# First projection on float32r halves, attention scores in two products, Fourier rows in nine equal tiles

## The edit

Stage A keeps the weights, scaled by the gain, as two float32r tensors, `wh` (rounded) and `wl` (the rest), and the transposed rows as `uh` and `ul` in the same way; each product becomes three. The weights come by blocks of 128 rows through two buffers, `late`, whose space later holds the output tiles. ScalarE now copies all of the transposed rows, VectorE subtracts. The first tile goes over the blocks outside and the column groups inside. Several scratch tensors share space, and the rotation uses two scratch products for four.

Stage C holds the keys twice, in partitions 0 to 63 and 64 to 127, and the queries as rounded part above and rest below, so that one product of 128 rows gives what two of 65 gave; the row maximum stays in the other product. The queries are loaded three times for once.

Stage B contracts nine tiles of 115 rows (the last of 113).

```diff
@@ first projection
-        w = st.sb("w", [P, KD, W1])
+        wh = st.sb("wh", [P, KD, W1], F32R)
+        wl = st.sb("wl", [P, KD, W1], F32R)
+        late = st.sb("late", [P, 2, W1])
...
-                for g in order:
-                    c0, width = cols[g]
-                    sp.dma_start(w[:, :, c0:c0 + width], w_dram[:, :, c0:c0 + width]).then_inc(w_loaded[g], 16)
+                for kd in range(KD):
+                    if kd >= 2:
+                        sp.wait_ge(wl_ready, kd - 1)
+                    sp.dma_start(late[:, kd % 2], d["w_in"][0, kd * P:(kd + 1) * P]).then_inc(w_loaded[kd % 2], 16)
...
+                def weights():
+                    for kd in range(KD):
+                        act.wait_ge(w_loaded[kd % 2], 16 * (kd // 2) + 16)
+                        nc.scalar.mul(wh[:, kd], late[:, kd % 2], gain[:, kd:kd + 1]).then_inc(wh_ready, 1)
...
-                    nc.scalar.copy(uT[:, k, KD // 2:KD], psT[:, KD // 2:KD]).then_inc(uT_a, 1)
+                    nc.scalar.copy(uh[:, k], psT[:]).then_inc(uh_ready, 1)
...
+                def products(g, k, kd):
+                    c0, width = cols[g]
+                    out, at = psG[g][:, 0:width], slice(c0, c0 + width)
+                    nc.tensor.matmul(out, uh[:, k, kd], wh[:, kd, at], start=(kd == 0), stop=False)
+                    nc.tensor.matmul(out, uh[:, k, kd], wl[:, kd, at], start=False, stop=False)
+                    return nc.tensor.matmul(out, ul[:, k, kd], wh[:, kd, at], start=False, stop=(kd == KD - 1))
...
-                    nc.vector.tensor_copy(uT[:, k, 0:KD // 2], psT[:, 0:KD // 2]).then_inc(uT_v, 1)
+                    dve.wait_ge(uh_ready, n + 1)
+                    nc.vector.tensor_tensor(ul[:, k], psT[:], uh[:, k], ALU.subtract).then_inc(ul_ready, 1)
@@ Fourier branch
+    JR = -(-(LF + 1) // JT)
+    LAST = LF + 1 - (JT - 1) * JR
...
-                    n = P if j < JT - 1 else LAST
+                    n = JR if j < JT - 1 else LAST
@@ first attention
-                        pool.dma_start(qa[0:HD, k], d["hT"][0:NQ * HD, bass.ds(at, P)].rearrange("(h c) s -> c h s", c=HD)).then_inc(q_loaded[k], 16)
+                        q = d["hT"][0:NQ * HD, bass.ds(at, P)].rearrange("(h c) s -> c h s", c=HD)
+                        for half in range(2):
+                            pool.dma_start(qq[half * HD:(half + 1) * HD, k], q).then_inc(q_loaded[k], 16)
+                        pool.dma_start(qa[0:HD, k], q).then_inc(q_loaded[k], 16)
...
+                    nc.vector.tensor_copy(qs[:, k], qq[:, k]).then_inc(qs_ready, 1)
+                    nc.vector.tensor_copy(qh[:, k], qa[:, k]).then_inc(qs_ready, 1)
+                    dve.wait_ge(qs_ready, 2 * n + 2)
+                    nc.vector.tensor_tensor(qs[HD:2 * HD, k], qq[HD:2 * HD, k], qs[HD:2 * HD, k], ALU.subtract).then_inc(q_ready, 1)
...
-                    nc.tensor.matmul(psS[slot][0:rows], kh[:, g, keys], high, start=True, stop=False)
-                    nc.tensor.matmul(psS[slot][0:rows], kh[:, g, keys], low, start=False, stop=False)
+                    nc.tensor.matmul(psS[slot][0:rows], kh[:, g, keys], both, start=True, stop=False)
                     nc.tensor.matmul(psS[slot][0:rows], kl[:, g, keys], high, start=False, stop=True).then_inc(s_done, 1)
```

More of the change, by code:

```diff
@@ L123, in stage_project1 @@
         x = st.sb("x", [P, 2, D])
-        sq = st.sb("sq", [P, D])
         stat = st.sb("stat", [P, 2, 4])
         u = st.sb("u", [P, 2, D])
-        uT = st.sb("uT", [P, 2, KD, P])
+        uh = st.sb("uh", [P, 2, KD, P], F32R)
+        ul = st.sb("ul", [P, 2, KD, P], F32R)
         hsq = st.sb("hsq", [P, NH, HD])
@@ L130, in stage_project1 @@
         hn = st.sb("hn", [P, NH, HD])
[L131 to L137, removed]
+        rt = st.sb("rt", [P, 2, NH, HD // 2])
+        hr = hsq
+        gs = late[:, 0, 0:4 * FW].rearrange("p (k c) -> p k c", k=2)
+        v = late[:, 0, 4 * FW:W1].rearrange("p (k c) -> p k c", k=2)
+        fin = late[:, 1, 0:2 * FW].rearrange("p (k c) -> p k c", k=2)
+        hT = late[:, 1, 2 * FW:W1].rearrange("p (k j c) -> p k j c", k=2, j=NH // 2)
         psT = st.ps("psT", [P, KD, P])
@@ L143, in stage_project1 @@
         order = (Q, KV, FIN, FG, AG)
-        w_loaded = [st.sem(f"w_loaded{g}") for g in range(5)]
+        w_loaded = [st.sem(f"w_loaded{k}") for k in range(2)]
         c_loaded = st.sem("c_loaded")
-        w_scaled = st.sem("w_scaled")
+        wh_ready = st.sem("wh_ready")
+        wl_ready = st.sem("wl_ready")
         eps_set = st.sem("eps_set")
@@ L156, in stage_project1 @@
         t_done = st.sem("t_done")
-        uT_a = st.sem("uT_a")
-        uT_v = st.sem("uT_v")
+        uh_ready = st.sem("uh_ready")
+        ul_ready = st.sem("ul_ready")
         g_done = [st.sem(f"g_done{g}") for g in range(5)]
@@ L242, in _ @@
                 act.wait_ge(eps_set, 1)
+                act.wait_ge(c_loaded, 64)
                 def stats(n, k, m):
                     act.wait_ge(x_loaded[k], 16 * m)
[L247 removed]
+                    act.wait_ge(u_free, n + 1)
+                    chain.link(nc.scalar.activation(u[:, k], x[:, k], ACT.Square, accum_out=stat[:, k, 0:1]))
                     chain.link(nc.scalar.activation(stat[:, k, 1:2], stat[:, k, 0:1], ACT.Ln, scale=1.0 / D, bias=eps[:, 0:1]))
                     nc.scalar.activation(stat[:, k, 2:3], stat[:, k, 1:2], ACT.Exp, scale=-0.5).then_inc(r_ready, 1)
+                def weights():
+                    for kd in range(KD):
+                        act.wait_ge(w_loaded[kd % 2], 16 * (kd // 2) + 16)
+                        nc.scalar.mul(wh[:, kd], late[:, kd % 2], gain[:, kd:kd + 1]).then_inc(wh_ready, 1)
                 def turned(n, k):
                     act.wait_ge(t_done, n + 1)
[L254 removed]
+                    nc.scalar.copy(uh[:, k], psT[:]).then_inc(uh_ready, 1)
                 def tile(n, k, m, m_next, meta):
@@ L269, in tile @@
                     act.wait_ge(hss_ready, n + 1)
-                    chain.link(nc.scalar.activation(hstat[:, 1], hstat[:, 0], ACT.Ln, scale=1.0 / HD, bias=eps[:, 0:1]))
-                    nc.scalar.activation(hstat[:, 2], hstat[:, 1], ACT.Exp, scale=-0.5).then_inc(hr_stat, 1)
+                    own = slice(NQ if meta else 0, NH)
+                    chain.link(nc.scalar.activation(hstat[:, 1, own], hstat[:, 0, own], ACT.Ln, scale=1.0 / HD, bias=eps[:, 0:1]))
+                    nc.scalar.activation(hstat[:, 2, own], hstat[:, 1, own], ACT.Exp, scale=-0.5).then_inc(hr_stat, 1)
                     act.wait_ge(g_done[FIN], n + 1)
@@ L276, in tile @@
                         turned(n + 1, 1 - k)
+                        act.wait_ge(g_stored[k], 16 * m)
                         act.wait_ge(g_done[FG], n + 1)
-                        act.wait_ge(ge_used, n + 1)
-                        nc.scalar.activation(ge[:, 0], psG[FG][:], ACT.Exp, scale=-1.0).then_inc(ge_ready, 1)
+                        nc.scalar.activation(gs[:, k, 0:FW], psG[FG][:], ACT.Exp, scale=-1.0).then_inc(ge_ready, 1)
                         act.wait_ge(g_done[AG], n + 1)
-                        nc.scalar.activation(ge[:, 1], psG[AG][:], ACT.Exp, scale=-1.0).then_inc(ge_ready, 1)
+                        nc.scalar.activation(gs[:, k, FW:2 * FW], psG[AG][:], ACT.Exp, scale=-1.0).then_inc(ge_ready, 1)
                 stats(0, 0, 1)
                 turned(0, 0)
+                weights()
                 with act.Fori(0, NT // 2) as i:
@@ L321, in turn @@
                     pe.sem_inc(u_free, 1)
-                def tile(n, k, meta=False, first=False):
[L324 to L330, removed]
-                        for kd in range(KD):
[L332 to L336, removed]
+                def products(g, k, kd):
[4 more added lines that the diff above has]
+                    return nc.tensor.matmul(out, ul[:, k, kd], wh[:, kd, at], start=False, stop=(kd == KD - 1))
@@ new lines, in tile @@
+                def tile(n, k, meta=False, first=False):
+                    pe.wait_ge(uh_ready, n + 1)
+                    pe.wait_ge(ul_ready, n + 1)
+                    if first:
+                        for g in order:
+                            pe.wait_ge(g_free[g], n + 1)
+                        for kd in range(KD):
+                            pe.wait_ge(wh_ready, kd + 1)
+                            pe.wait_ge(wl_ready, kd + 1)
+                            for g in order:
+                                m = products(g, k, kd)
+                                if kd == KD - 1:
+                                    m.then_inc(g_done[g], 1)
+                        turn(n + 1, 1 - k)
+                    else:
+                        for g in (KV, FIN) if meta else order:
+                            pe.wait_ge(g_free[g], n + 1)
+                            for kd in range(KD):
+                                m = products(g, k, kd)
+                            m.then_inc(g_done[g], 1)
+                            if g == FIN and not meta:
```

(74 more changed lines are left out.)

11 lines of the change are left out of this document (2 added, 9 removed).

## The program it belongs to

```python
h = jnp.concatenate([meta, x], axis=1)                  # 16 + 2048 rows of 1024
u = rmsnorm(h, norm_g[i])
proj = jnp.einsum('bld,de->ble', u, w_in[i])            # 2304 columns
f_in, f_gate, q, k, v, a_gate = jnp.split(proj, SPLIT_POINTS, axis=-1)
f_out = fourier_branch(f_in, w_fmix[i], b_fmix[i]) * jax.nn.silu(f_gate)
a_out = attention_branch(q, k, v, q_norm_g[i], k_norm_g[i], cos, sin, n_tok) * jax.nn.silu(a_gate)
```

## Baseline

| | before |
|---|---|
| median of 3 runs | 5686.05 us (5685.67 to 5692.78) |
| profiled execution | 5685.27 us, span 5683.7 us |
| granted TensorE clock, mean of the span | 0.845 |
| TensorE matmul busy | 4678.9 us (82%) |
| VectorE busy | 2531.1 us (45%) |
| ScalarE busy | 1768.2 us (31%) |
| HBM traffic | 102 GB/s over the span |

### One profiled run, no edit

One profiled execution on the slowest core, in us unless ns is written; L12 is line 12 of the kernel. 1 busy time (PEld: TensorE's weight loads), 2 busy tenths in 40 slices (PEclk: granted clock), 3 DMA queues, 4 the chain that ended last, 5 costly groups with the idle time before them and its releaser, 6 DMA issues. The chain is left out here.

```text
span 5683.7 us, 59198 instructions
## 1 busy us (share of the span) xinstructions
PE 4678.9 (82%) x18917; PEld 3133.4 (55%) x18917; DVE 2531.1 (45%) x4012; ACT 1768.2 (31%) x3681; POOL 903.0 (16%) x941
## 2 busy tenths in 40 slices
PE   7999899799999778976456999834468769999688
PEld 4554233366666667864004666534457647777476
DVE  4444677655555321013894544435532512222255
ACT  1111000377777322223103544412222112121255
POOL 0000200000000110000001221136610043333110
PEclk9999778799999888888556777866689579999799
DMA  3111300100000442124302101022234169999632
GB/s 112 55 51 48 92 30 18 26 10 9 11 11 9 154 139 80 62 65 109 82 11 64 37 22 22 8 78 70 74 132 154 55 261 369 365 367 366 241 117 98
DMA packets 246967, 580.09 MB, mean 102 GB/s; under 512 B 64595, under 2 KB 127257, under 8 KB 219085
## 3 DMA queue, kind: packets, MB, share of 16 engines
q1 hardware_dynamic: 198697, 311.96, 17.4%
q0 software_dynamic: 48176, 267.01, 12.9%
HBM read 449.31 MB, written 132.19 MB: 102 GB/s over the span
## 5 line engine op out<-in xcount | busy, mean ns | idle before, releaser
L970 DVE TENSOR_TENSOR C_el<-C_e,C_eh 128x512 fp32r<-128x512 f32 (+1 forms) x544 | 374.5, 691 | 367.7 <-ACT C_eh L1002 367.7
L332 PE MATMUL A_psG<-A_w,A_uT 128*128 128x512 f32 (+1 forms) x1312 | 517.6, 554 | 14.4 <-DVE A_w L372 6.4
L1001 ACT ACTIVATE C_e<-C_psS 128x512 f32<-128x512 f32 (+1 forms) x544 | 325.5, 598 | 243.6 <-PE C_psS L1022 243.6
L332 PEld LDWEIGHTS A_psG<-A_w,A_uT 128*128 128x128 f32 x1312 | 249.8, 192 | 260.9 <-issue 252.8
L620 DVE TENSOR_REDUCE B_mx<-B_ps 128x1 f32<-128x1024 f32 x256 | 310.4, 1223 | 122.6 <-PE B_ps L711 112.8
L1002 ACT ACTIVATE C_eh<-C_psS 128x512 fp32r<-128x512 f32 (+1 forms) x544 | 322.3, 592 | 0.0
L811 PE MATMUL M_ps<-M_kb,M_qb 96*128 96x512 bf16 (+2 forms) x320 | 147.2, 555 | 148.7 <-DVE M_mx L837 78.9
L2937 DVE COPY X_xT<-X_psT 128x512 f32<-128x512 f32 x64 | 44.3, 692 | 488.2 <-PE X_psT L2835 488.2
L1020 PE MATMUL C_psS<-C_qh,C_kh 65*128 65x512 f32 (+1 forms) x544 | 222.2, 409 | 37.9 <-DVE C_ql L949 31.1
L2846 PE MATMUL X_psG<-X_wg,X_xT 128*128 128x256 f32 x1024 | 233.5, 381 | 5.1 <-DMA X_wu<-in_w_up_e,X_ix 4.9
L1205 PE MATMUL O_psH<-O_wh,O_mh 128*128 128x512 f32 x512 | 206.9, 404 | 30.2 <-DVE O_ml L1241 30.2
(11 more groups left out here) (500 smaller groups left out, 9869.7 us busy)
## 6 DMA issues: line engine op xcount, KB each, us to landing
y<-X_y SPq DMA_DIRECT2D x64, 512.0 KB, 4.6
L_xs<-xm SPq DMA_DIRECT2D x64, 256.0 KB, 3.7
A_x<-in_x SPq DMA_DIRECT2D x16, 512.0 KB
A_w<-in_w_in SPq DMA_DIRECT2D x4, 2048.0 KB, 17.3
gates<-A_gs SPq DMA_DIRECT2D x16, 512.0 KB, 2.7
O_mixed<-attn SPq DMA_DIRECT2D x32, 256.0 KB, 3.8
O_gt<-gates SPq DMA_DIRECT2D x16, 512.0 KB, 4.6
O_rs<-in_x SPq DMA_DIRECT2D x16, 512.0 KB, 3.5
```

The lines of the kernel that those rows point to most:

```text
L332: m = nc.tensor.matmul(psG[g][:, 0:width], uT[:, k, kd], w[:, kd, c0:c0 + width], start=(kd == 0), stop=(kd == KD - 1))
L970: nc.vector.tensor_tensor(el[0:rows, slot], e[0:rows, slot], eh[0:rows, slot], ALU.subtract).then_inc(el_done, 1)
L1001: nc.scalar.activation(e[0:rows, slot], psS[slot][0:rows], ACT.Exp)
```

## On the chip

Run time went up by 1.5%.

The changed kernel takes 5769.52 us, median of four runs (5765.74 to 5771.88), against 5685.86 us before, the median of four runs as well: a ratio of 1.0146, with a 95% interval from 1.0128 to 1.0163. It is slower by 84 us. The profiled execution took 5770.84 us, with a span of 5769.3 us.

What follows compares the result with a forecast made beforehand. Both stages that lose work were taken as bound by TensorE. Projection 80 us, attention 122 us and row tiles nothing sum to 202 us; less 14 us for the clock, 5686 us becomes 5498 us, range 5460 to 5565 us.

Steps and rivals of the forecast that it cites:

- The step that failed: Fourier branch (stage B): nine row tiles of 115 are as many products as before, so nothing gained or lost.
- The projection: First projection (stage A): a tile falls from 32.73 to 27.0 us, 91 us in 16 tiles, 80 us gained net.
- the weights that come through two buffers: First projection: each buffer refilled only after both halves are made, so the first tile ends about 10 us later.
- The attention: First attention (stage C): one product of six goes, 0.232 us in 544 steps, 126 us; 122 us after the start.
- The start of the attention: First attention: two more loads per tile hide, but the start costs 4 us more.
- The clock of the dense stages: Projection and attention: both move towards the 0.90 clock granted a stage of dense 128-row float32r products; 14 us taken back.
- The way to a slower kernel: Denser products bring TensorE to 1.2 GHz for 300 us of work, kernel 5784 us; chance of slower 0.02.

## Afterwards

### Why the prediction was wrong

**The main cause.** Cutting the Fourier rows into nine tiles of 115 made the Fourier stage 257.5 us longer (449.4 to 706.9 us), more than the two other parts gave back. With the Fourier tiles put back and all else changed, the kernel took 5512.2 us, against 5769.5 us with them and 5685.9 us before. The larger part is TensorE's clock: the same 1205 matmuls took 615.8 us for 412.2, at a granted clock of 0.51, the 1.2 GHz level nearly throughout, for 0.79 before. The table products contract over 115 rows for 128 and stand in turn with score products of 64 rows. With the operands padded by zeros and the same products over 128 rows, the clock was 0.84 and they took 410.3 us for 615.8. With the loads of before and the products cut to the first 115 rows of each tile, which leaves the other rows out of the sums, it was 0.52 and they took 599.7 us for 412.5. These 187 us are the clock alone. The other 70 of the 257.5 us are the loads, which landed later: the first product came 91.1 us into the stage for 37.2, which is 53.9 us, and some 16 us more lie behind it, where TensorE waited 16.5 us for 1.3 ahead of the second pair of tables.

**The step that failed** put the new row tiles of the Fourier stage at no cost: "Nine row tiles of 115 are as many products as before: nothing." The number of products is indeed the same, 1205 matmuls in that stretch, and at the low clock a pair of table products takes 1.51 us over 115 rows as over 128. What failed is to price a stage by the count of its instructions with the clock held fixed. The profile before had the warning: its Fourier stage ran at 0.79 from the first table product on, with PE busy for 397 of 412 us, and the clock fell from 1.00 to 0.50 within 3.7 us of the first product of the short tile of 9 rows, with no idle time ahead of it, and came back among products of 128 rows. The even tiles remove the one short tile of each pass and make every tile shorter than 128 rows.

The Trainium skill, in "TensorE: Matmul & The Clock Gate", section "What's actually happening", says that the clock is set by how busy the PE has been of late. The fall at idle agrees with this case (0.50 while the stage waited for its loads), but the long stretch does not: PE was busy for 585 of 615.8 us and stayed at 0.51. Here the measurement decides, and the products over 115 rows did not raise the clock though they kept the engine busy; the same ones over 128 rows did, to 0.84.

**The loads** were not looked at in the prediction, though their shape changed. A table load of 115 rows kept the DMA engines busy to 0.3 at some 120 GB/s, for over 0.9 at some 373 GB/s, and the piece of 113 rows went at 24 GB/s. The Trainium skill, in "DMA: Bandwidth & Descriptors", section "Why a DMA increments its semaphore by 16 and not by 1", says that a DMA is spread over the largest number of engines up to 16 that divides its slowest dimension on both sides. By that rule 115 rows go over 5 engines, 113 over 1 and 128 over 16, and the trace agrees: 120/373 is 0.32, beside 5/16 = 0.31, and 24/373 is 0.064, beside 1/16 = 0.063. With the direct loads cut at row 112 the share rose to 0.9 in most of the time, the first table product came at 59.4 us for 91.1, and the kernel took 5723.0 us for 5769.5. What holds the other 21 us back, beside the 38 us with loads of 128 rows, was not taken apart.

**The projection** was right in its mechanism. Three float32r products for one in float32 were to bring a tile to 27.0 us; it took 27.10. In 16 tiles this is 90 us. The stage became 73.7 us shorter, so some 16 us went back, and nearly all at its start: 10 were forecast for the weights that come through two buffers. TensorE's larger waits in the first 110 us came to 43.2 us for 30.2 before. The granted clock was 0.91, 0.74 and 0.91 in the 20 us windows from 40 to 100 us, for 1.00 before in all three, which the forecast did not have; how the 16 us divide between the two was not measured.

**The attention** was forecast at 122 us and gave 95.4. The product that is gone was worth what was said: 0.232 us in 544 steps is 126.2 us, and a free step went from 1.39 to 1.15 us. What was mis-sized are the waits. The waits of TensorE in the attention after the change, as total, times and longest:

```profile
PE C_psS L1050 <- DVE C_qs L978: 40.5, 1, 40.5
PE C_psO L1077 <- DVE C_el L999: 16.9, 15, 1.1
...
PE C_psO L1074 <- ACT C_eh L1031: 3.5, 15, 0.2
```

and the first of them before:

```profile
PE C_psS L1020 <- DVE C_ql L949: 31.1, 1, 31.1
```

The start of the attention waits 9.4 us more (40.5 for 31.1) for the split queries, where 4 were forecast. And once per tile TensorE waits up to 1.1 us for the low part of the exponentials, 16.9 us in all, and 3.5 us more for ScalarE; before, neither wait stood among its waits. With three VectorE operations for two in the split of the queries and a step 0.24 us shorter, the reserve of the pipeline is used up once per tile; that this split is what delays VectorE there is argued from the order of its instructions and was not tested. 126.2 - 9.4 - 16.9 - 3.5 is 96.4 us, beside the 95.4 measured.

**The clock of the dense stages** was to cost 14 us, because a stage of dense products had been granted only 0.90. Behind the start of the projection it cost nothing that can be seen: the projection was granted 1.00 from 100 to 400 us, as before, and the attention 0.96 over the whole stage, as before.

**The way to a slower kernel** was named, a fall to the 1.2 GHz level, and priced at 5784 us, near the 5769.5 measured, but it was laid to the denser products, and a slower kernel was given 2 in 100. That the figure came near is luck: the fall was in another stage, for another reason. The tiles of 115 alone, without a denser product anywhere, took 5935.7 us; the denser products alone, without those tiles, 5512.2 us. The dense products kept the clock, and the 115-row products of the Fourier stage did not.

### What to carry to other kernels

Equal tiles are not better tiles: here it paid to fill the partitions with 128 rows and leave one short rest, or to pad with zeros, which cost three memsets ahead of the products and brought TensorE back from 0.51 to 0.84 of its clock. Both at once, loads of 128 rows with the short tile padded, was not run. When a change alters the rows of a product, read the granted clock in short windows around the products of other heights that the kernel already has, before pricing it as nothing. A row count in a load is a matter of its own: look at the DMA share and GB/s of a load after its partition count changes, and try cutting it: at row 112 of 115 the share went from 0.3 to 0.9.

### What the runs showed of the hardware

- A TensorE that was busy for 95% of 616 us stayed at 0.51 of its clock with float32 products over 115 rows in turn with bf16 ones over 64 rows, and was granted 0.84 with the first over 128 rows, 13 to 15 of which held zeros. So the rows that an instruction names count here, even where they hold zeros.
- Few rows alone are not enough to bring the clock down: the attention before the change ran products over 65 and 128 rows at 0.98 (1100 to 1860 us). Those are float32r products back to back; the Fourier stage mixes float32 and bf16 ones. Nor do products over 128 rows always bring it back: the output products of the Fourier stage ran at 0.50 from 720 to 750 us in the kernel before, with TensorE busy for 29.0 of the 30 us. What exactly moves the clock was not settled.
- A DMA of 115 rows moved some 120 GB/s, one of 113 rows 24 GB/s, one of 128 rows some 373 GB/s, each with no other loads than those of the tables in flight.
